# Attention scores in row halves, router logits and squares in column quarters, in a decoder layer with 32 experts

**Trace summary.** One profiled execution on the slowest core, in us unless ns is written; L12 is line 12 of the kernel. 1 busy time (PEld: TensorE's weight loads), 2 busy tenths in 40 slices (PEclk: granted clock), 3 DMA queues, 4 the chain that ended last, 5 costly groups with the idle time before them and its releaser, 6 DMA issues.

```text
span 1314.2 us, 14959 instructions
## 1 busy us (share of the span) xinstructions
PE 1186.3 (90%) x5921; PEld 663.6 (50%) x5921; DVE 256.1 (19%) x478; ACT 174.8 (13%) x297; POOL 0.9 (0%) x6
## 2 busy tenths in 40 slices
PE   8999999999898999898989889798989898897987
PEld 6878877888844534344343424243443434242433
DVE  2144322311202202021120202020211202020202
ACT  2233211100201101011010101010110101010101
POOL 0000000000000000000000000000000000000000
PEclk9999999999999999999999999999999999999998
DMA  9622232344599999999999999999999999999995
GB/s 382 264 97 96 97 128 96 128 142 147 215 392 385 386 411 416 418 418 416 420 414 422 414 422 413 421 416 418 418 416 420 414 423 414 421 415 420 416 417 194
DMA packets 78893, 446.29 MB, mean 340 GB/s; under 512 B 6896, under 2 KB 8048, under 8 KB 41232
## 3 DMA queue, kind: packets, MB, share of 16 engines
q1 hardware_dynamic: 78384, 443.64, 83.5%
q10 hardware_dynamic: 480, 2.23, 0.4%
HBM read 444.80 MB, written 1.05 MB: 339 GB/s over the span
## 4 chain that ended last, share of the span: by engine, by line
PE 65%; DMA 23%; DVE 7%; issue 2%; ACT 1%; SPq 1%; DVEq 0%
DMA ring<-in_w_gate_up 23%; PE ps L422 20%; PE ps L694 17%; PE ps L658 17%; DVE arena L1133 3%; PE ps L704 2%; PE ps L667 2%; DVE arena L1147 2%; DVE arena L1149 2%; DVE arena L1146 1%; DMA ring<-in_mix_w 1%; ACT arena L902 1%; PE ps L495 1%; PE ps L463 1%; PE ps L679 0%
## 5 line engine op out<-in xcount | busy, mean ns | idle before, releaser
L658 PE MATMUL ps<-ring,arena 128*64 128x512 f32 x1984 | 443.6, 595 | 86.7 <-DMA ring<-in_w_gate_up 73.1
L658 PEld LDWEIGHTS ps<-ring,arena 128*64 128x64 f32 x1984 | 157.9, 137 | 371.5 <-issue 345.4
L422 PE MATMUL ps<-arena,ring 128*128 128x256 f32 (+1 forms) x1184 | 270.6, 385 | 1.4 <-DVE arena L1048 1.1
L694 PE MATMUL ps<-ring,arena 128*64 128x512 f32 x1008 | 225.6, 600 | 22.6 <-DVE arena L1149 22.6
L422 PEld LDWEIGHTS ps<-arena,ring 128*128 128x128 f32 x1184 | 223.1, 191 | 37.3 <-issue 5.3
L694 PEld LDWEIGHTS ps<-ring,arena 128*64 128x64 f32 x1008 | 70.2, 138 | 156.4 <-issue 130.7
L1140 DVE COPY arena<-ps 128x1024 f32<-128x1024 f32 x16 | 19.6, 1225 | 574.1 <-PE ps L658 574.1
L893 ACT ACTIVATE arena<-ps 128x1024 f32<-128x1024 f32 x16 | 16.4, 1024 | 518.8 <-PE ps L658 518.8
L638 PE MATMUL ps<-arena 128*128 128x128 f32 x512 | 62.2, 281 | 1.5 <-DVE arena L1133 1.5
L638 PEld LDWEIGHTS ps<-arena 128*128 128x128 f32 x512 | 59.8, 195 | 5.0 <-issue 5.0
L704 PE MATMUL ps<-arena 128*128 128x256 f32 x256 | 62.0, 386 | 0.0
(11 more groups left out here) (173 smaller groups left out, 485.7 us busy)
## 6 DMA issues: line engine op xcount, KB each, us to landing
ring<-in_w_gate_up SPq DMA_DIRECT2D x248, 1024.0 KB, 18.6
ring<-in_w_down SPq DMA_DIRECT2D x126, 1024.0 KB, 20.0
ring<-in_mix_w SPq DMA_DIRECT2D x37, 1024.0 KB, 4.9
arena<-in_w_gate_up SPq DMA_DIRECT2D x8, 1024.0 KB, 10.2
arena<-in_w_down SPq DMA_DIRECT2D x2, 1024.0 KB, 16.1
arena<-in_consts ACTq DMA_DIRECT2D x1, 1424.0 KB, 12.4
arena<-in_xT SPq DMA_DIRECT2D x2, 544.0 KB, 5.1
out<-arena SPq DMA_DIRECT2D x4, 256.0 KB, 2.6
```

The costliest lines, as they stand in the source:

```text
L422: last = mm(ps[:, PROJ + half, 0:rhs.shape[-1]], w[:, k, half * P:(half + 1) * P], rhs, start=(k == 0), stop=(k == KC - 1))
L658: last = mm(ps[half, GATE + b], xeT[:, j, half], w[x][:, b * 512:(b + 1) * 512], start=(j == 0), stop=(j == 7))
L694: last = mm(ps[half, UP + b], e_act[:, k, half], w[x][:, f * D + b * 512:f * D + (b + 1) * 512], start=(k == 0), stop=(k == 7))
```

**Starting point.**

| | before |
|---|---|
| median of 3 runs | 1317.79 us (1317.7 to 1317.9) |
| profiled execution, its own time | 1316.01 us |
| its span | 1314.2 us |
| TensorE matmul busy | 1186.3 us (90%) |
| VectorE, ScalarE busy | 256.1 us (19%), 174.8 us (13%) |
| DMA | 446.29 MB, mean 340 GB/s |
| chain that ended last | PE 65%, DMA 23%, DVE 7% |
| attention with projections, 60 to 162 us | PE busy 100.76 of 102 us, DMA 98 GB/s |
| experts, 520 to 900 us | PE busy 331.67 of 380 us, DMA 418 GB/s |

**Reference program.**

```python
# sliding-window attention, 16 heads of 64 features on 2 key/value heads
s = jnp.einsum('bqhgd,bkhd->bhgqk', q_blk, keys).astype(jnp.float32) * scale
s = s - slopes[:, :, None, None] * dist          # then masked, softmax with a sink
...
h = h + merged @ w_out[layer]                    # out of attention and retention
...
h = h + moe_ffn(rms_norm(h, ffn_norm_gain[layer]), w_router[layer], ...)
...
# moe_ffn: top-4-of-32 experts
logits = (t @ w_router + b_router).astype(jnp.float32)
top_logit, top_idx = lax.top_k(logits, TOP_K)
top_w = jax.nn.softmax(top_logit, axis=-1)
```

**Modification.** The scores of the two heads of a pair become matmuls over 64 rows each, from one tile of keys (`k_two`) whose upper and lower 64 rows are the two heads; the zeroed halves and the GpSimd memsets go. The router's weights and the ones become the stationary operand, 32 columns wide: four chunks of features go to the four column quarters of TensorE, so that an output bank holds partial logits (its first 256 columns) and partial sums of squares (the next 256) of four chunks, in 4 x 32 partitions. There are two such steps of four chunks, one behind output projection 5 and one behind the last, instead of eight. ScalarE then copies both parts to SBUF, and TensorE adds the four quarters up, and brings tokens back to the partitions, with a matmul against a constant 0/1 matrix (`fold`); this fold stands behind the 16 transposes of u2.

```diff
--- before.py
+++ after.py
@@ -76,7 +76,7 @@
 
 def _const_layout():
     at = 0
-    for name, n in (("ones", P), ("ident", P), ("heads2", P), ("halves", 2), ("eps", 1), ("eps64", 1), ("slopes", 2 * HEADS),
+    for name, n in (("ones", P), ("ident", P), ("heads2", P), ("halves", 2), ("eps", 1), ("eps64", 1), ("slopes", 2 * HEADS), ("fold", EXPERTS),
                     ("tri", P), ("iota", TOK), ("alibi", SCW), ("decay", RH * TOK), ("decay_meta", RH * TOK)):
         CONST_COLS[name] = (at, n)
         at += n
@@ -119,6 +119,7 @@
     slope = 2.0 ** (-8.0 * np.arange(1, HEADS + 1) / HEADS)
     by_pair = np.stack([slope[:PAIRS], slope[PAIRS:]], 1)
     put("slopes", np.broadcast_to(by_pair[None, None], (P, 2, PAIRS, 2)))
+    put("fold", (p[:, None] % EXPERTS == np.arange(EXPERTS)[None]) * 1.0)
     put("tri", (p[:, None] < p[None, :]) * 1.0)
     put("iota", np.broadcast_to(np.arange(TOK)[None], (P, TOK)))
 
@@ -200,11 +201,12 @@
 
 
         r_rv = region(3 * D)
-        kz = cut(r_rv, 0, (2, ALL))
+        k_two = cut(r_rv, 0, (ALL,))
         v_kv = cut(r_rv, 2 * ALL, (2, P))
         v_meta = cut(r_rv, 2 * ALL + 2 * P, (P,), META)
         rv_tok, rv_meta = cut(r_rv, 0, (2, D)), cut(r_rv, 2 * D, (D,), META)
         hsq = cut(r_rv, 0, (KC, TOK))
+        part_sq, part_logit = (cut(r_rv, KC * TOK + i * TOK, (TOK,)) for i in range(2))
         gu_raw = cut(r_rv, 0, (16, P))
 
         r_p = region(2 * 2 * SCW + 4 * BLK + 6 * BLK)
@@ -255,6 +257,7 @@
         PROJ, SCORE, PT_META, PT, PV = 0, 2, 4, 5, 7
         COUNT, WT, LOGIT = 2, 3, 3
         GATE, UP, Y = 0, 2, 4
+        folded, folded_sq = ps[:, COUNT, TOK:TOK + 2 * EXPERTS], ps[:, PROJ, 0:2]
         y_ps = ps[:, Y:Y + 4, :].rearrange("p b (c t) -> p (b c) t", t=TOK)
 
 
@@ -267,7 +270,6 @@
         mix_stat = sem("mix_stat")
         mix_root = sem("mix_root")
         mix_r = sem("mix_r")
-        zeros_set = sem("zeros_set")
         proj_done, proj_read = sem("proj_done"), sem("proj_read")
         k_sq, k_stat, k_root = sem("k_sq"), sem("k_stat"), sem("k_root")
         k_ready, v_turned, v_ready = sem("k_ready"), sem("v_turned"), sem("v_ready")
@@ -283,6 +285,7 @@
         gate_sig = sem("gate_sig")
         h_sq, h_root, h_r, u2_ready = sem("h_sq"), sem("h_root"), sem("h_r"), sem("u2_ready")
         u2_turned, u2tok_ready = sem("u2_turned"), sem("u2tok_ready")
+        parts_read, h_folded, logit_folded = sem("parts_read"), sem("h_folded"), sem("logit_folded")
         logit_done, top_ready, route_exp = sem("logit_done"), sem("top_ready"), sem("route_exp")
         chosen_ready, counted, pairs_ready = sem("chosen_ready"), sem("counted"), sem("pairs_ready")
         wgt_ready, wgt_turned, wgtT_ready = sem("wgt_ready"), sem("wgt_turned"), sem("wgtT_ready")
@@ -377,15 +380,6 @@
                 sp.wait_ge(final_ready, b + 1)
                 sp.dma_start(out[:, 2 * b:2 * b + 2], x_sb[:, 2 * b:2 * b + 2, META:ALL]).then_inc(stored, 16)
             sp.wait_ge(stored, 64)
-
-
-        @block.gpsimd
-        def _(pool):
-            for n, v in enumerate((kz[DH:P, 0, :], kz[0:DH, 1, :])):
-                if n >= 1:
-
-                    pool.wait_ge(zeros_set, n)
-                nc.gpsimd.memset(v, 0.0).then_inc(zeros_set, 1)
 
 
         @block.tensor
@@ -454,13 +448,14 @@
 
                 if j == 0:
                     pe.wait_ge(q_ready, 1)
-                    pe.wait_ge(k_ready, 2)
-                    pe.wait_ge(zeros_set, 2)
+                    pe.wait_ge(k_ready, 1)
                 else:
                     pe.wait_ge(score_read, j)
-                for x in range(2):
-                    mm(ps[:, SCORE + x, 0:B1K], qT[:, j, 0:BLK], kz[:, x, 0:B1K], start=True, stop=True)
-                    last = mm(ps[:, SCORE + x, B1K:SCW], qT[:, j, BLK:TOK], kz[:, x, :], start=True, stop=True)
+                heads = (slice(0, DH), slice(DH, P))
+                for x, f in enumerate(heads):
+                    mm(ps[:, SCORE + x, 0:B1K], qT[f, j, 0:BLK], k_two[f, 0:B1K], start=True, stop=True)
+                for x, f in enumerate(heads):
+                    last = mm(ps[:, SCORE + x, B1K:SCW], qT[f, j, BLK:TOK], k_two[f, :], start=True, stop=True)
                 last.then_inc(scored, 1)
 
             def turn_probs(j):
@@ -599,28 +594,39 @@
             for c in range(AT[("ga", 5)] + 1, AT[("out", 0)]):
                 project(c)
 
-            def route(k):
-
-                pe.wait_ge(u2_ready, k + 1)
-                pe.wait_ge(h_sq, k + 1)
-                for t in range(2):
-                    block_t = slice(t * P, (t + 1) * P)
-                    mm(ps[:, LOGIT, t * EXPERTS:(t + 1) * EXPERTS], u2T[:, k, block_t], w_rt[:, k],
-                       start=(k == 0 and t == 0), stop=(k == KC - 1), skip_group_check=True)
-                    at = 2 * EXPERTS + t
-                    last = mm(ps[:, LOGIT, at:at + 1], hsq[:, k, block_t], ones[:, 0:1],
-                              start=False, stop=(k == KC - 1), skip_group_check=True)
-                last.then_inc(logit_done, 1)
+            def route(g):
+
+                pe.wait_ge(u2_ready, 4 * g + 4)
+                for i in range(4):
+                    mm(ps[EXPERTS * i:EXPERTS * (i + 1), LOGIT, 0:TOK], w_rt[:, 4 * g + i], u2T[:, 4 * g + i],
+                       start=(g == 0), stop=(g == 1), skip_group_check=True)
+                pe.wait_ge(h_sq, 4 * g + 4)
+                for i in range(4):
+                    last = mm(ps[EXPERTS * i:EXPERTS * (i + 1), LOGIT, TOK:2 * TOK], ones[:, 0:EXPERTS], hsq[:, 4 * g + i],
+                              start=False, stop=(g == 1), skip_group_check=True)
+                return last
 
             for k in range(KC):
                 project(AT[("out", k)])
-                if k >= 1:
-                    route(k - 1)
-            route(KC - 1)
+                if k == 5:
+                    route(0)
+            route(1).then_inc(logit_done, 1)
             for t in range(2):
                 for k in range(KC):
                     last = turn(ps[:, Y + 2 * t + k // 4, (k % 4) * P:(k % 4 + 1) * P], u2T[:, k, t * P:(t + 1) * P], ident)
                 last.then_inc(u2_turned, 1)
+
+            fold = const("fold")
+            pe.wait_ge(parts_read, 1)
+            for t in range(2):
+                last = mm(folded_sq[:, t:t + 1], part_sq[:, t * P:(t + 1) * P], fold[:, 0:1],
+                          start=True, stop=True)
+            last.then_inc(h_folded, 1)
+            pe.wait_ge(parts_read, 2)
+            for t in range(2):
+                last = mm(folded[:, t * EXPERTS:(t + 1) * EXPERTS], part_logit[:, t * P:(t + 1) * P], fold,
+                          start=True, stop=True)
+            last.then_inc(logit_folded, 1)
 
             pe.wait_ge(chosen_ready, 1)
             mm(ps[:, COUNT, 0:EXPERTS], const("tri"), chosen[:, 0], start=True, stop=True)
@@ -871,8 +877,12 @@
             for k in range(KC):
                 act.wait_ge(proj_read, AT[("out", k)] + 1)
                 A(hsq[:, k], x_sb[:, k, META:ALL], ACT.Square).then_inc(h_sq, 1)
-            act.wait_ge(logit_done, KC)
-            A(root_tok, ps[:, LOGIT, 2 * EXPERTS:2 * EXPERTS + 2], ACT.Sqrt, bias=const("eps"),
+            act.wait_ge(logit_done, 1)
+            A(part_sq, ps[:, LOGIT, TOK:2 * TOK], ACT.Copy).then_inc(parts_read, 1)
+            act.wait_ge(parts_read, 1)
+            A(part_logit, ps[:, LOGIT, 0:TOK], ACT.Copy).then_inc(parts_read, 1)
+            act.wait_ge(h_folded, 1)
+            A(root_tok, folded_sq, ACT.Sqrt, bias=const("eps"),
               scale=1.0 / D).then_inc(h_root, 1)
             act.wait_ge(top_ready, 1)
             for t in range(2):
@@ -940,11 +950,7 @@
             dve.wait_ge(k_root, 1)
             dve.wait_ge(proj_read, 2)
             link(V.reciprocal(root, root))
-            dve.wait_ge(zeros_set, 2)
-            for x in range(2):
-                f = slice(x * DH, (x + 1) * DH)
-                V.scalar_tensor_tensor(kz[f, x], tmp[f, 0, 0:ALL], param("k_gain")[f], root[f], ALU.mult,
-                                       ALU.mult).then_inc(k_ready, 1)
+            V.scalar_tensor_tensor(k_two, tmp[:, 0, 0:ALL], param("k_gain"), root, ALU.mult, ALU.mult).then_inc(k_ready, 1)
 
             dve.wait_ge(mix_root, 2)
             V.tensor_scalar(v_tok, v_tok, EPS, DH * EPS, ALU.add, ALU.mult).then_inc(mix_r, 1)
@@ -1068,8 +1074,9 @@
             dve.wait_ge(h_root, 1)
             V.reciprocal(r_tok, root_tok).then_inc(h_r, 1)
             dve.wait_ge(h_r, 1)
+            dve.wait_ge(logit_folded, 1)
             for t in range(2):
-                last = V.scalar_tensor_tensor(logits[:, t], ps[:, LOGIT, t * EXPERTS:(t + 1) * EXPERTS], r_tok[:, t:t + 1],
+                last = V.scalar_tensor_tensor(logits[:, t], folded[:, t * EXPERTS:(t + 1) * EXPERTS], r_tok[:, t:t + 1],
                                               param("b_router"), ALU.mult, ALU.add)
             link(last)
```

**Estimate beforehand.** TensorE was taken to bound attention, DMA the expert stage, whose stream follows pair 0's start. Attention's 3.3 us and routing's 1.5 make 4.8, less perhaps 0.3, giving 1313.3 us, range 1310.3 to 1316.3.

**After the run.** The edit hardly moved the run time (-0.41%).

The changed kernel took 1310.72 us (median of six runs, 1310.4 to 1314.35) beside 1317.07 us for the kernel before (six runs): ratio 0.9959, 95% interval 0.9948 to 0.997, so 0.3 to 0.5% faster. The six executions of one kernel lie up to 4 us apart; the profiled execution of the changed kernel took 1314.35 us, one of the longer ones, against 1316.01 us for that of before. The two traces must therefore be compared stage by stage, and not by their ends. Four of the six executions after had a mean granted clock of 0.995 (1310.4 to 1310.9 us), two had 0.992 (1313.9 and 1314.35 us).

A forecast was written before the change was run, and what follows sets the result against it.

The forecast's parts named there:

- 3.3 us in attention: Attention stage: each head pair's scores save about 0.4 us, by eight, as the 64-row halves work at once.
- 1.5 us in routing: Routing: the projection's earlier end less the longer tail nets 0.7 to 2.3 us, say 1.5.
- The scores: Attention: one head pair's scores hold TensorE 0.9 to 1.0 us instead of 1.41, less the cost of switching the array's shape.
- The forecast's premise: Attention scores: each float32 matmul shows as two instructions that must follow one another on their half.
- The projections end 3.8 to 4.6 us sooner: Last output projection: one group step of 0.9 to 1.7 us replaces six routing steps, 5.5 us, ahead of it.
- Most of that is given back in the tail: Last projection's end to square root: grows from 2.6 to 4.9 to 5.7 us, giving back 2.3 to 3.1 us.
- The forecast's 347.8 us for the projection's end: Kernel before: the last output projection ends at 347.8 us, with u2 ready 1.4 us later and the square root 2.6.
- the forecast's worst case: Attention and routing: neither rows nor quarters overlap, group steps take 3.4 us, projection ends 2 us sooner, tail grows 4.7; 1320.5 us.
- The expert stage follows the start of pair 0: Expert stage, DMA-bound: its queue runs dry around pair 0's first releases, so the stream follows pair 0's start; 4.8 us pass on.
- Less perhaps 0.3 us: Way into the expert stage: of the 4.8 us gained in attention and routing, perhaps 0.3 us do not pass on.

**Why the prediction was right, and where its steps were off.**

The forecast was 1313.3 us, 4.5 us below the kernel before, as the sum of 3.3 us in attention and 1.5 us in routing, less 0.3 us on the way into the expert stage. The kernel took 1310.72 us beside 1317.07, a ratio of 0.9959 (0.9948 to 0.997), which is 4 to 7 us. It became faster mainly because the scores of two heads run at once in the two 64-row halves of TensorE in a stage where it hardly waits: there a pair's scores take 0.91 us instead of 1.41, and that part alone measured 2.55 us. The routing part adds about 1 us (alone: 1.03 us, and its interval reaches up to no gain). A kernel whose trace is that of the changed one in attention and in the tail of routing, with the four score matmuls written in another order, measured 3.57 us less than the kernel before on the chip on which the parts measured 2.55 and 1.03.

That the changed kernel's own six executions gave 6.35 us goes with their clock. Four of them had a mean granted clock of 0.995 (1310.4 to 1310.9 us) and two 0.992 (1313.9 and 1314.35 us); the kernel with the other order had 0.995 in one of ten (1310.68 us) and 0.992 or 0.993 in nine (1312.1 to 1314.7 us). At the same clock the two agree. At 0.995 the kernel before took 1316.1 us in the median, with the scores alone 1312.9 us, and the single such execution with the routing alone 1313.7 us: 3.2 and 2.4 us less, together 5.6, beside 5.4 us less for the kernel with the other order, all on one chip. Why one kernel has the higher clock more often than another is not settled, and part of the measured 6.35 us is luck in it.

- **The scores: right, and the cause is shown.** Forecast: 0.9 to 1.0 us for a pair instead of 1.41. Measured: 0.91 us. With both heads put on the same 64 rows (which leaves out the second head's scores) the same matmuls took 1.60 us and the kernel 1318.07 us beside 1316.55 us of the kernel before. So the overlap of the halves is the gain; 64 rows without it cost more than 128, not less. The forecast's premise, that the two instructions of a matmul follow one another on their half, is what the starts of the single instructions show: one at a time on one half, two at a time on two. The stage shows 2.85 us of gain where 3.3 were forecast (eight times 0.4 is 3.2): the 0.50 us of a pair are cut by 0.09 us of longer time from the last transposes to the scores (0.33 to 0.42 us), and by 0.10 us from the next projection's start to the attention matmuls behind it (3.55 to 3.65 us). That leaves 0.31 us for each pair but the first and the last, which gave 0.60 and 0.39. That a change of the array's shape costs time shows in these 0.09 and 0.10 us: with both heads on the same 64 rows, where nothing overlaps, the two stretches take 0.42 and 3.65 us again, and with the routing part alone, whose scores use 128 rows, 0.33 and 3.54 us. Within the 0.91 us it shows as the 0.33 us from the last two instructions to the next projection (140.85 to 141.18), 0.23 with 128 rows.

- **The projections end 3.8 to 4.6 us sooner: right.** It is 4.15 us with the routing part alone. A step between two projections had held TensorE 0.81 us (334.98 to 335.79 us; the forecast took the 0.91 us of the one at the end), and the group of 16 instructions holds it 1.00 us (335.07 to 336.07), so 6 x 0.81 - 1.00 = 3.9 us; the rest is in the projections, of which one right behind another takes 3.45 us instead of 3.54. Four quarters overlap nearly in full: eight instructions of 256 columns pass in 0.46 us. Sixteen instructions of 256 columns in a projection take 3.54 us, so eight one after another would take about 1.8 us, an estimate.

- **Most of that is given back in the tail: right in kind, 2.03 us where 2.3 to 3.1 were forecast.** From VectorE's start on the last projection it took 0.86 us to the group, 1.00 us for the group, 1.82 us for the transposes and 0.54 us from the fold of the squares to the square root, 4.22 us in all instead of 2.19; the forecast had 0.70 us for the last of these. With the transposes doubled it was 5.97 us, so they stand in the path. But they are not all of it, and the forecast left the other path out: ScalarE copies both parts (until 346.07 us) and then loads a function table (346.10 to 347.38 us) ahead of the square root at 347.50. By these rows, an estimate, the square root could have started at most 0.12 us sooner with the transposes behind the fold; no run tried that. The forecast's 347.8 us for the projection's end is where its weight loads end, the next matmul begins at 348.02; on a difference this does not tell. With 3.4 us for the group, the forecast's worst case, its own terms give 4.85 us of longer tail, not 4.7.

- **The expert stage follows the start of pair 0: right.** From ScalarE's first copy of pair 0 to its first of pair 15 it took 888.0 to 888.4 us in all eight traces, though pair 0 began anywhere from 360.69 to 365.69 us. From pair 0's first matmul to the last sum it was 946.82 us before, 947.11 after, and 947.37 with doubled transposes; the one exception, 945.77 us with the score matmuls in another order, goes with the clock in the last pair (half clock for 3.4 instead of 6.8 us; 1.20 of the 1.34 us are there). Of the 7.00 us by which the projections' end moved, only the 4.00 that reached the start of pair 0 could pass on; the DMA queue merely ran empty (share 0.00 from 364 to 366 us, where before it fell to 0.71 in the window from 366 to 368).

- **"Less perhaps 0.3 us" on the way to pair 0: the step that was mis-sized, 0.97 us.** The forecast did not look at the clock. Since the transposes now run ahead of the routing chain, TensorE stands idle 2.67 us ahead of the counting matmul instead of 1.40, and the stretch at half clock (granted 0.50) over counting and gather lasts 6.8 us instead of 3.4. From the square root to pair 0 it took 13.31 us before, 14.28 after, 13.11 with attention alone, whose wait is still 1.40 us, and 14.28 with routing alone. With idle matmuls in the wait, the low stretch was 3.4 us again and the way 13.53 us. In two other kernels with the longer wait (the scores' matmuls in another order; the transposes doubled) the low stretch was 10.2 us and the way 15.70 and 15.51 us, so its length varies at one and the same wait. That the longer wait is the cause is therefore likely and not shown: all five traces with it have 6.8 or 10.2 us and all three without it 3.4, but from 23 to 31 us, and in the last pair, the low stretch was 3.4 us in some traces and 6.8 in others, at the same work and the same waits in the last pair.

- **Sum.** In the two profiled executions, 2.85 + 4.15 - 2.03 - 0.97 - 0.29 = 3.71 us from the first scores on. Their ends differ by only 1.65 us, because the changed kernel's execution reached its first scores 2.06 us later, with half clock for much of the time from 20 to 30 us. That belongs to the execution: other kernels with the change's attention reached them from 62.07 to 64.36 us.

**What to carry to other kernels.**

Where two matmuls each need 64 rows in a stage where TensorE hardly waits, put them on the two row halves instead of padding with zeros; count what the change of shape costs on both sides (here 0.2 us of 0.5). When work is packed and moved towards the end of a stage, follow the chain behind it: a shorter stage whose tail now includes work that used to fill a wait gains only the difference, and the emptied wait may also cost clock (here the stretch at half clock lasted 6.8 us instead of 3.4, and the wait is only the likely cause). Follow every engine in that tail: here ScalarE's copies and table load end at 347.38 us, TensorE's transposes and the fold of the squares at 347.46. With gains of 0.1 to 0.3%, compare the stretches between the same events in the traces; single executions differ by more than the effect, and executions of like mean clock are the ones to set side by side.

**What the runs showed of the hardware that was not expected.**

- Score matmuls written as 144, 272 columns of one row half and then 144, 272 of the other ran as 144, 144, 272, 272 in the trace, and a pair took 0.91 us either way. So the trace has them in another order than the kernel's text. No run tells whether the engine or a step ahead of it changed the order.
- Two matmuls over 64 rows in the same row half are dearer than the same columns over 128 rows: 1.60 us against 1.41 us for one pair's four (the order of the four differed too).
- The stretch at half clock around counting and gather lasted 3.4 us in three traces, 6.8 us in three and 10.2 us in two, and the way from the square root to pair 0 went with it: 13.11 to 13.53, 14.28, and 15.51 to 15.70 us. Two other stretches at half clock, from 23 to 31 us and in the last pair, lasted 3.4 or 6.8 us; with 3.4 us the first scores began at 62.05 to 62.45 us, with 6.8 at 63.65 to 64.36.
- Executions of one kernel sort by their mean granted clock: the kernel before took 1314.2 to 1314.8 us at 0.996, 1315.4 to 1316.8 at 0.995, and all but one of its eight executions at 0.994 took 1317.5 to 1318.1 (33 executions on one chip).
